# Compression pages copied to a scratch tensor first, and two stages' step counts changed

## The edit

The pages of the compression are copied, early in the kernel, from the cache to a scratch tensor in device memory in which each partition's line of 16 pages lies together (16 KB). GpSimd issues the first 128 page copies during the projection, SyncE the other 128 behind the last loads of the prompt's attention. The compression then loads each half of a sample with one DMA of 2 MB in place of 16 of 128 KB. Its first-layer weights are laid out on the host as one tensor and come in one DMA in place of four, and its page table in on-chip memory is gone. The compression stage gets 92 steps of the slots' loop in place of 103, and the attention over selected rows 51 in place of 40. The number of compression steps also sets in which steps VectorE leaves every second addition to TensorE.

```diff
@@ -45,6 +45,9 @@
 S_QA, S_QB, S_QM, S_KA, S_KS, S_KW, S_KI, S_QI, N_SLOT = 0, 4, 8, 12, 14, 16, 18, 19, 21
 
 
+HALF_PAGES, PAGE_GROUP = DB * NPAGE // 2, 4
+
+
 def bucket_bounds():
 
     n = np.arange(PAST + 1)
@@ -80,8 +83,8 @@
 FIRST_TILES = 1
 RETRIEVE_HALF, MERGE, LATE, NEXT_AT, RETRIEVE_NEXT, LAST_AT, RETRIEVE_LAST = 44, 66, 36, 90, 24, 114, 94
 TURN, LINEAR, NORM = 4, 16, 9
-INDEX, COMPRESS, SELECT, PICKED = 28, 103, 44, 14
-WIN_AT, MEMORY, CMP_AT, DSA_ROWS, DSA_AT, SEL_ROWS, SEL_AT = 16, 60, 14, 26, 18, 12, 40
+INDEX, COMPRESS, SELECT, PICKED = 28, 92, 44, 14
+WIN_AT, MEMORY, CMP_AT, DSA_ROWS, DSA_AT, SEL_ROWS, SEL_AT = 16, 60, 14, 26, 18, 12, 51
 LAST_MERGE, LAST_TURN, LAST_LINEAR, LAST_NORM, LAST_ROWS = 10, 3, 10, 6, 30
 GATHERED, MIXED = 8, 25
 SAMPLE_ROWS = 485
@@ -550,6 +553,12 @@
             sp.dma_start(k.gate_bh[:], k.s["gates"].rearrange("b (h c) -> (b h) c", c=3)).then_inc(k.gates_in, 16)
             sp.dma_start(k.o["win_kv_s"][:, 0:WIN - 1], k.i["cache_win_kv"][:, 1:WIN]).then_inc(k.stores("old_rows"), 16)
         sp.dma_start(k.first_w, k.block_of("w_gate", 0)).then_inc(k.first_w_in, 16)
+        ids = k.kc_t[0:1, 0, :HALF_PAGES].bitcast(I32)
+        k.page_ids(sp, "sp", ids, HALF_PAGES)
+        sp.wait_ge(k.page_ids_in["sp"], 16)
+        k.copy_pages(sp, "sp", ids, HALF_PAGES, HALF_PAGES, 2 * HALF_PAGES)
+        for name in ("pool", "sp"):
+            sp.wait_ge(k.pages_out[name], 16 * HALF_PAGES)
         sp.wait_ge(k.gates_in, 16)
         sp.wait_ge(k.stores("old_rows"), 16)
 
@@ -1119,6 +1128,8 @@
         with self.ctx:
             self.store_sems = {n: nc.alloc_semaphore(name=f"stored_{n}") for n in ("new_rows", "old_rows", "mem_rows", "y_even", "y_odd", "y_sample")}
             self.first_w_in, self.gates_out, self.gates_in = (nc.alloc_semaphore(name=n) for n in ("first_w_in", "gates_out", "gates_in"))
+            self.page_ids_in = {n: nc.alloc_semaphore(name=f"page_ids_in_{n}") for n in ("pool", "sp")}
+            self.pages_out = {n: nc.alloc_semaphore(name=f"pages_out_{n}") for n in ("pool", "sp")}
             self.constants()
             xT = self.sb("xn_t", [P, KD, NCOL])
             self.xT = xT
@@ -1223,6 +1234,18 @@
         self.beside = None
         return first, tables, rows
 
+    def page_ids(self, eng, name, table, first):
+
+        eng.dma_start(table, bass.AP(self.i["page_table"].tensor, first, [[0, 1], [1, HALF_PAGES]])).then_inc(self.page_ids_in[name], 16)
+
+    def copy_pages(self, eng, name, table, first, lo, hi):
+
+        for e in range(lo, hi):
+            page = eng.value_load(table[0:1, e - first:e - first + 1], min_val=0, max_val=NPOOL - 1)
+            n, k = e // (NPAGE // 2), e % (NPAGE // 2)
+            eng.dma_start(self.s["cmp_pages"][n, :, 2 * PAGE * k:2 * PAGE * k + 2 * PAGE],
+                         self.i["cache_cmp_kv"][bass.ds(page, 1)].rearrange("a p w -> (a p) w")).then_inc(self.pages_out[name], 16)
+
     def project(self, ctx, first):
         pr = self.pr = self.sb("proj", [P, NT, IN_W], F32, ctx)
         self.project_heads(pr)
@@ -1289,6 +1312,18 @@
                 @block.sync
                 def _(sp):
                     load(sp, 0)
+            self.beside.next_step = 20
+            with self.block(40, apart=True) as block:
+                @block.gpsimd
+                def _(pool):
+                    ids = self.qs_t[0:1].rearrange("p a b -> p (a b)").bitcast(I32)
+                    pool.wait_ge(self.mixed_in, 2 * NT)
+                    self.page_ids(pool, "pool", ids, 0)
+                    pool.wait_ge(self.page_ids_in["pool"], 16)
+                    for m in range(0, HALF_PAGES, PAGE_GROUP):
+                        yield m / HALF_PAGES
+                        self.copy_pages(pool, "pool", ids, 0, m, m + PAGE_GROUP)
+
             self.beside.next_step = 5
             with self.block(62) as block:
                 @block.sync
@@ -1729,8 +1764,7 @@
     def sample_compress_weights(self, ctx, wts):
         i = self.i
         w2 = self.sb("cs_w2", [P, P], F32, ctx)
-        table = self.sb("cs_table", [1, DB * NPAGE], I32, ctx)
-        weights_in, table_in, zeroed = (self.gather_sem(f"cs_{n}") for n in ("weights_in", "table_in", "zeroed"))
+        weights_in, zeroed = (self.gather_sem(f"cs_{n}") for n in ("weights_in", "zeroed"))
         with self.block() as block:
             @block.vector
             def _(dve):
@@ -1738,21 +1772,17 @@
 
             @block.sync
             def _(sp):
-                sp.dma_start(table[:], bass.AP(i["page_table"].tensor, 0, [[0, 1], [1, DB * NPAGE]])).then_inc(table_in, 16)
-                for c in range(2):
-                    for j in range(2):
-                        src = bass.AP(i["w_cmp1"].tensor, (2 * c + j) * STRIDE * DH * HID, [[HID, P], [2 * DH * HID, STRIDE // 2], [1, HID]])
-                        sp.dma_start(wts[:, c, :, HID * j:HID * j + HID], src).then_inc(weights_in, 16)
+                sp.dma_start(wts.rearrange("p c r n -> p (c r n)"), i["w_cmp_pairs"]).then_inc(weights_in, 16)
                 sp.wait_ge(zeroed, 1)
                 for c in range(2):
                     half = slice(DH * c, DH * c + DH)
                     sp.dma_start(w2[half, half], i["w_cmp2"][c]).then_inc(weights_in, 16)
-        return w2, table, weights_in, table_in
+        return w2, weights_in
 
     def compress_samples(self, tmp, wts, weights, part):
 
         nc, i, ident = self.nc, self.i, self.ident
-        w2, table, weights_in, table_in = weights
+        w2, weights_in = weights
         tag = "cs"
         kc_t, vc, peh = self.kc_t, self.vc, self.cmp_peh
         NBUF, HALF = 3, NCH_S // 2
@@ -1782,16 +1812,11 @@
             with self.block(COMPRESS) as block:
                 @block.sync
                 def _(sp):
-                    sp.wait_ge(table_in, 16)
                     for n in range(2 * DB):
                         if n >= NBUF:
                             yield at((n - NBUF) // 2, 0.1 + 0.5 * ((n - NBUF) % 2))
                             sp.wait_ge(part_mm, n - NBUF + 1)
-                        for k in range(NPAGE // 2):
-                            e = NPAGE // 2 * n + k
-                            page = sp.value_load(table[0:1, e:e + 1], min_val=0, max_val=NPOOL - 1)
-                            sp.dma_start(ch[:, n % NBUF, k].rearrange("p c r g n -> p (c r g n)"),
-                                         i["cache_cmp_kv"][bass.ds(page, 1)].rearrange("a p w -> (a p) w")).then_inc(page_in[n % NBUF], 16)
+                        sp.dma_start(ch[:, n % NBUF].rearrange("p k c r g n -> p (k c r g n)"), self.s["cmp_pages"][n]).then_inc(page_in[n % NBUF], 16)
 
                 def keep(eng, copy, done, parity):
                     def run(u, h):
@@ -1809,8 +1834,8 @@
                 def _(pe):
                     def first(n):
                         if n == 0:
-                            pe.wait_ge(weights_in, 96)
-                        pe.wait_ge(page_in[n % NBUF], 16 * (NPAGE // 2) * (n // NBUF + 1))
+                            pe.wait_ge(weights_in, 48)
+                        pe.wait_ge(page_in[n % NBUF], 16 * (n // NBUF + 1))
                         if n >= 2:
                             pe.wait_ge((part_act, part_dve)[n % 2], n // 2)
                         for c in range(2):
@@ -4208,7 +4233,7 @@
 _FLAT = {"cache_a_kv": 3, "cache_win_kv": 3}
 _SCRATCH = [("gate8", (6, DB, 512)), ("bias_back", (16, 640)), ("bias_pos", (PAST + P, 16)), ("gates", (DB, 24)), ("score", (DB, PAST)),
             ("self_logit", (3, DB, HQ)), ("bias_head", (16, PAST)), ("cand", (P, TOPA_S)), ("bar", (DB,)), ("w8", (DB, IH)),
-            ("h", (SEQ, D))]
+            ("h", (SEQ, D)), ("cmp_pages", (2 * DB, P, 2 * PAGE * NPAGE // 2))]
 
 
 def kernel(**inputs):
@@ -4242,6 +4267,9 @@
             a = _np.ascontiguousarray(a).reshape(6, P, 4 * 512)
         if name in ("w_out", "w_pq"):
             a = _np.ascontiguousarray(a.reshape(KD, P, 2, 512).transpose(2, 1, 0, 3)).reshape(2, P, KD * 512)
+        if name == "w_cmp1":
+            pairs = a.reshape(2, 2, STRIDE // 2, 2, DH, HID).transpose(3, 4, 0, 2, 1, 5)
+            put("w_cmp_pairs", _np.ascontiguousarray(pairs).reshape(P, -1))
         if name == "cmp_pe":
             a = _np.ascontiguousarray(a.transpose(0, 2, 1))
         if name == "sub_keys":
```

## What the kernel has to compute

```python
cmp_all = jnp.concatenate([cache_cmp_kv[page_table].reshape(db, past, KVB, 2, DH), kv_cmp], axis=1)
kv_c = norm_k(compress(cmp_all, W), W['g_kcmp'])
o_cmp, sel, sel_ok = nsa_compressed(q_b, qpos, kv_c, table_b, -(-L // SLC_LEN))
o_slc = nsa_selected(q_b, qpos, sel, sel_ok, ..., table_b)

def compress(rows, W):
...
    w1 = W['w_cmp1'].reshape(2, r, CMP_STRIDE, DH, CMP_HID)
    h = sum(jnp.einsum('bnrgcd,crdh->bngch', ch, w1[:, j])[:, j:j + n_cmp] for j in range(r))
    pe_h = jnp.einsum('crd,crdh->ch', W['cmp_pe'], W['w_cmp1'])
    h = jax.nn.gelu(h + pe_h)
    return jnp.einsum('bngch,chd->bngcd', h, W['w_cmp2'])
```

```python
a = jax.nn.gelu(jnp.einsum('nhkd,nd->nhk', W['u_tab'][e], xb).astype(jnp.float32))
return jnp.einsum('nhk,nhkd->nd', (g * a).astype(xb.dtype), W['v_tab'][e])
```

## Where the time went without the edit

| | before |
|---|---|
| median of three runs | 2380.23 us |
| profiled execution, its own time | 2387.47 us |
| its span | 2385.8 us |
| TensorE matmul busy | 1768.8 us (74%) |
| VectorE busy | 1732.4 us (73%) |
| ScalarE busy | 702.2 us (29%) |
| GpSimd busy | 841.8 us (35%) |
| DMA, mean over the span | 722.40 MB, 303 GB/s |
| queue of the indirect gathers | 577.16 MB, 60.1% of 16 engines |
| queue of the plain loads | 139.44 MB, 16.0% of 16 engines |

### Its profile

One profiled execution on the slowest core, in us unless ns is written; L12 is line 12 of the kernel. 1 busy time (PEld: TensorE's weight loads), 2 busy tenths in 40 slices (PEclk: granted clock), 3 DMA queues, 4 the chain that ended last, 5 costly groups with the idle time before them and its releaser, 6 DMA issues. The chain is left out here.

```text
span 2385.8 us, 25204 instructions
## 1 busy us (share of the span) xinstructions
PE 1768.8 (74%) x6715; PEld 975.5 (41%) x6715; DVE 1732.4 (73%) x3933; ACT 702.2 (29%) x2087; POOL 841.8 (35%) x833
## 2 busy tenths in 40 slices
PE   7989998988799888966775956687564354965355
PEld 3367566653344344322224933454332223551021
DVE  2553677521579988999998899777568885786975
ACT  2011356630144534333432212233222131321222
POOL 1000143310033333444545532263327775332451
PEclk9999979999899999988996577798776575557777
DMA  5132330046199999899999999999989899899987
GB/s 153 50 103 71 103 134 2 2 189 270 40 401 419 418 422 414 330 404 353 404 421 372 418 357 383 342 345 379 351 312 403 329 400 417 347 349 425 420 354 308
DMA packets 167945, 722.40 MB, mean 303 GB/s; under 512 B 36074, under 2 KB 79667, under 8 KB 95803
## 3 DMA queue, kind: packets, MB, share of 16 engines
q0 software_dynamic: 84384, 577.16, 60.1%
q1 hardware_dynamic: 81698, 139.44, 16.0%
q10 hardware_dynamic: 1720, 4.19, 0.5%
HBM read 713.17 MB, written 11.61 MB: 304 GB/s over the span
## 5 line engine op out<-in xcount | busy, mean ns | idle before, releaser
L3973 ACT ACTIVATE ex_coef<-ex_dots 128x1 f32<-128x1 f32 x512 | 103.9, 203 | 991.9 <-DVE ex_dots L3950 941.5
L3916 POOL DMA_INDIRECT ex_pairs<-in_uv_tab,e_idx x147 | 192.5, 1309 | 407.4 <-issue 169.8
L3916 POOL DMA_INDIRECT branch_rows_t<-in_uv_tab,e_idx x159 | 180.3, 1134 | 250.1 <-DVE heads_t L3945 144.4
L3916 POOL DMA_INDIRECT heads_t<-in_uv_tab,e_idx x146 | 175.2, 1200 | 237.4 <-DVE heads_t L3945 135.7
L3950 DVE CUSTOM_DVE_ANT_0 branch_rows_t<-branch_rows_t,heads_t 128x1024 f32<-128x1024 f32 x159 | 193.7, 1221 | 52.1 <-DMA branch_rows_t<-in_uv_tab,e_idx 51.2
L3950 DVE CUSTOM_DVE_ANT_0 ex_pairs<-ex_pairs,heads_t 128x1024 f32<-128x1024 f32 x147 | 179.2, 1221 | 58.3 <-DMA ex_pairs<-in_uv_tab,e_idx 57.1
L3950 DVE CUSTOM_DVE_ANT_0 heads_t<-heads_t 128x1024 f32<-128x1024 f32 x146 | 178.1, 1221 | 43.2 <-DMA heads_t<-in_uv_tab,e_idx 42.0
L1327 PE MATMUL in_acc<-in_w,xn_t 128*128 128x512 f32 (+3 forms) x448 | 169.7, 535 | 5.9 <-issue 2.9
L4007 PE MATMUL ex_y_ps<-ex_pairs,heads_t 128*128 128x512 f32 x204 | 113.4, 686 | 68.7 <-ACT heads_t L3980 68.3
L3975 ACT ACTIVATE ex_coef<-ex_coef,e_gate 128x1 f32<-128x1 f32 x512 | 150.8, 295 | 16.6
L4007 PE MATMUL ex_y_ps<-branch_rows_t,heads_t 128*128 128x512 f32 x224 | 120.1, 666 | 45.1 <-ACT heads_t L3980 40.6
(11 more groups left out here) (792 smaller groups left out, 3452.5 us busy)
## 6 DMA issues: line engine op xcount, KB each, us to landing
cs_ch<-in_cache_cmp_kv SPq DMA_DIRECT2D x256, 128.0 KB, 7.7
fq_wg<-in_w_gate SPq DMA_DIRECT2D x9, 2048.0 KB, 12.1
fq_wb<-in_w_branch SPq DMA_DIRECT2D x9, 1024.0 KB, 16.3
in_w<-in_w_in SPq DMA_DIRECT2D x4, 2048.0 KB, 10.8
fs_blocks<-in_w_branch SPq DMA_DIRECT2D x6, 1024.0 KB, 19.5
heads_t<-in_w_mem_kv SPq DMA_DIRECT2D x4, 1024.0 KB, 7.1
bias_t<-tmp_bias_back SPq DMA_DIRECT2D x4, 1024.0 KB, 10.1
ex_pairs<-in_w_gate SPq DMA_DIRECT2D x2, 2048.0 KB, 27.4
```

What stands on the lines that cost most here:

```text
L3916: pool.indirect_dma_start(out=pair(s), out_offset=None, in_=i["uv_tab"], in_offset=bass.IndirectOffsetOnAxis(ap=idx[:, t, m:m + 1], axis=0 ...
L3973: act.activation(c, dots[:, t, m:m + 1], ACT.Gelu_apprx_tanh).then_inc(gelu_done, 1)
```

## Timing with the edit

Run time went down by 1.1%.

The changed kernel takes 2356.70 us, the median of four runs (2353.65 to 2360.22), against 2381.09 us for the kernel before (2372.84 to 2398.56). The ratio is 0.9885, with a 95% interval of 0.9856 to 0.9914: 24 us faster. The profiled execution spans 2358.1 us, against 2385.8.

A forecast was written before the change was run, and what follows sets the result against it. The prediction took the slots' loop to be bound by the DMA engines where the change acts (share 0.95 in the compression's stretch). Gains of 17 + 3 + 6 = 26 us took 2380 to 2354 us, range 2328 to 2382.

The forecast's parts named there:

- 17 us from the pages' shorter DMA time: Compression's page loads: 33.57 MB in 16 KB lines take 85 us, not 102, so 17 us leave the saturated loop.
- TensorE's wait for pages, 43 us: Compression's stretch: TensorE's 43 us wait for pages shrinks, but lies behind the same DMA limit and is not added.
- 6 us from the selected attention's eleven steps: Selected attention, DMA share only 0.90 of 130 us: eleven more steps bring back half of 13 idle us, 6 us.
- 3 us from the weights: Weight loads: their small packets become long ones, an estimated gain of 3 us.
- nothing for the copies: Early stretches: copies run where DMA engines stand almost idle and GpSimd waits 194 us, so they count nothing.
- The rival on the slower side, 2400 us: Early copies delay GpSimd's constants and outlast the prompt's attention; loop starts 45 us later; slower by over 1%: chance 0.09.

## Afterwards

### Why the prediction was right, and where it failed

The prediction was 2354 us in a range of 2328 to 2382; the kernel takes 2356.7 us. It bounded the loop by the DMA engines, and summed three gains to 26 us; 24 were measured. That the sum came so close is luck: its largest term, 17 us, stands on a mechanism that the runs refute, a cost of the page reads that it did not have is worth about 9, and its term for the selected attention, 6 us, measured 12.

The main causes, as the runs isolate them: about 12 of the 24 us come from the eleven steps given to the selected attention (with that count alone put back the kernel took 2368.9 us), and about 9 from no longer reading the pages from the cache through the page table (with that alone put back it took 2365.1 and 2365.4 us).

**17 us from the pages' shorter DMA time: this step failed.** The prediction held that reading the pages in lines of 16 KB in place of pieces of 1 KB saves DMA time, and that in a loop whose DMA share is 0.95 this time comes off the end. The DMA time did fall, from 102 to 82 us. But with the loads cut back into 1 KB pieces from the same scratch tensor, so that the pages took 104 to 105 us again, the kernel took 2357.9 and 2356.4 us in two sets of runs, 1 us above and level with the change's 2356.7 and 2356.8. In the same window that kernel and the change move the same 367 GB/s at DMA shares of 0.97 and 0.91: part of such a share is time in which engines hold small pieces, and at 0.95 it was not the limit that the prediction took it for. Reading the pages from the cache through the page table, with everything else as in the change, took 2365.1 and 2365.4 us, so about 9 us do come from no longer reading them that way. In that kernel SyncE issues page loads for 339 us and waits only 4 us of them for a buffer, since the lookup of the page's number before each load keeps two issues at least 1.09 us apart; with the short pieces from the scratch tensor the smallest distance is 0.36 us, and SyncE waits 42 us for buffers. That late pages can hold up slots was seen at its plainest in the kernel with the new step counts alone and no staging: TensorE did nothing for 10 us, then VectorE for 10 us, in which the DMA engines moved 8 GB/s. That the slow issuing is the whole cause of the 9 us is argued from these rows and not shown; no run kept the lookup and read from the scratch tensor.

**TensorE's wait for pages, 43 us, not added because it "lies behind the same DMA limit".** Right not to add it, for a reason that does not hold. The 43 us were not to be had, since with short pieces from the scratch tensor 33 to 43 us of such waits cost no time; but the runs bear out no DMA limit for them to lie behind. With the cache reads the waits were 45 and 53 us in two executions. Whether the 9 us lie in these waits is not shown.

**6 us from the selected attention's eleven steps: right stretch, half the size.** With these steps alone put back to 40 the kernel took 2368.9 us against 2356.8, so they are worth 12 us, half of the whole gain. The prediction took half of the DMA share's missing tenth of 130 us, and had no row for the half. The rate told more than the share: that window moved 355 GB/s, and 408 were reached in it afterwards, so 13% of the rate were missing. The prediction read the loss off the DMA share alone. What the rows of the stage show under it is that TensorE, at a granted clock of 0.50, needs 65 us to turn the keys whatever the step count, and that 44 slots pass beside the stage in 123.4 us where 36 passed in 114.9.

**Nothing from the compression's 92 steps.** The prediction gave them no term, and that is what they are worth: with staging and 40 steps for the selected attention, 103 and 92 steps take 2369.6 and 2368.9 us. What they do is pay for the other eleven.

**3 us from the weights, nothing for the copies.** The prediction worked its 3 us out of no row. In slots 0 to 208, at whose end the weights load, nine profiled executions with the weights in one load took 617.1 to 620.7 us, on the mean 618.8, and the two with four loads 621.5 and 622.1: about 3 us, though the ranges nearly touch. The first slot came at 660.1 and 660.9 us in the two kernels without copies, and at 660.6 to 668.1, on the mean 664.6 us, in the nine with copies: about 4 us that the prediction counted as nothing. Together they should cancel. The medians say 4 to 5 us of gain instead (2369.7 us with the steps alone, 2365.1 and 2365.4 with copies, weights and the cache reads), which is inside the intervals of both; that remainder is not explained.

**The rival on the slower side, 2400 us.** It wanted the copies to hold up GpSimd or the end of the prompt's attention by 45 us, a figure for which it gave no row. GpSimd's constants came 2.7 us later and the first slot about 4. GpSimd's queue had the room that its idle 194 us promised.

So the gain of 24 us is made of about 12 from the room for the selected attention and about 9 from reading the pages from the scratch tensor without the page table, with some 3 us open between weights and copies. By parts, the staging alone took 2369.6 us and the step counts alone 2369.7, against 2379.2 before.

### What to carry to other kernels

- A high DMA share is not a throughput limit by itself. Set GB/s beside it: at one rate of 367 GB/s, the share went from 0.91 to 0.97 when only the page loads were cut into smaller pieces, and the kernel's time didn't move.
- Where a stage runs beside a loop and one engine sets the stage's pace, give the stage as many steps as it has time for. Look for a window in which that engine is full and the loop's own engines are not; the steps come from a stage that has them to spare, which one run with only that count changed shows.
- Ask of each queue that issues loads how long it waits for a free buffer. One that waits 4 us in 339 has no slack. Then look at the smallest distance between its issues: here a lookup before each load made it 1.09 us in place of 0.36.

### What the runs showed of the hardware

- Loads of 8 partitions of 16 KB lines, 16 in a row for the same 2 MB, brought the core's traffic down from 363 to 217 GB/s at a DMA share of 0.84, and the kernel from 2357 to 2596 us. The same bytes in 16 loads of 128 partitions cost nothing.
- SyncE issued a load of 128 KB every 0.36 us at best, and every 1.09 us at best when it first read the page's number from a table in on-chip memory; the read itself took 0.27 us.
- GpSimd issued a plain copy of 128 KB between two places of device memory every 1.2 us on average, 0.52 us of it busy, in 150 us for 128, and such a copy landed after 2.3 us (median). 67 MB of traffic in and out could be hidden in the first 500 us, for about 4 us by the start of the first slot.
- Two executions of the same kernel can differ by 10 us in one stretch with no change of clock (550.9 and 560.8 us for slots 236 to 384 with the cache reads), so a single profile cannot carry a difference of that size.
